# Gated norms of a hybrid decoder step: gates moved into the preceding stage, norms taken in pairs of tiles

### Which function is being tuned?

```python
def rmsnorm(x, g):
    xf = x.astype(jnp.float32)
    return xf * lax.rsqrt(jnp.mean(xf * xf, axis=-1, keepdims=True) + EPS) * g
...
    o_gla = rmsnorm(o_gla, p['gla_norm']) * jax.nn.silu(gg.reshape(b, t, GLA_HEADS, GLA_DV))
...
    o_dn = (rmsnorm(o_dn, p['dn_norm']) * jax.nn.silu(dz.reshape(dhs))).reshape(b, t, MIX_HALF)
    out = jnp.concatenate([o_sb, o_dn], axis=-1) @ p['w_out']
```

### Which lines change?

The sigmoid of the gate tiles (with its table load, and the load of the Ln and Exp table behind it) and its product with the gate move out of `gated_norm`: in layer 0 into `gla_states`, in layer 1 into `delta_sample`, there between the copy of `rows_k` and the copy of `u` on ScalarE. `delta_sample` also gets two splits of the output projection's weights, the high parts of source tiles 0 to 3 on ScalarE, and their low parts on VectorE behind the gate product. Its SyncE stream no longer waits for its stores; `out_memory_query` does so before it loads keys. In `gated_norm` the sums of squares, Ln, Exp and the last products are handed over in pairs of tiles, and the multiplication by gain and gate is done tile by tile.

```diff
--- before.py
+++ after.py
@@ -692,6 +692,7 @@
                 self.feed(sp, xq.at + SLOTS)
                 self.tile_done(sp, legs[1], 15)
                 sp.wait_ge(self.scale_ready.sem, norm.scale + 1)
+                sp.wait_ge(self.stored.sem, self.stored.count)
                 for b0 in KEY_ORDER[0:2]:
                     self.load_keys(sp, i, b0)
                 self.feed(sp, xo.at + SLOTS)
@@ -1245,6 +1246,7 @@
                 act.wait_ge(self.tensor_out.sem, self.tensor_out.at(2))
                 self.act.tell(nc.scalar.activation(kt.rearrange("p a b -> p (a b)"), self.banks(2, 2), ACT.Copy),
                               self.scalar_out)
+                self.gates_on_scalar(GG, self.EVEN_GATES)
 
                 act.wait_ge(self.tensor_out.sem, self.tensor_out.at(5))
                 self.act.step(nc.scalar.activation(self.o[:, 0:4, 0:T], self.ps[:, 0:4, :], ACT.Copy))
@@ -1283,6 +1285,7 @@
                     self.dve.tell(nc.vector.tensor_tensor(
                         kv[:, b0:b0 + 2], self.ps[:, 4 + b0 // 2, :].rearrange("p (b j e) -> p b j e", b=2, j=2),
                         k2.to_broadcast([P, 2, 2, P]), ALU.mult), self.vector_out)
+                self.gates_on_vector(dve, GG, self.EVEN_GATES)
 
             @block.gpsimd
             def _(pool):
@@ -1353,29 +1356,39 @@
                 ins.then_inc(self.tensor_out.sem, 1)
                 self.tensor_out.count += 6
 
-    def gated_norm(self, n, gate, gain, following=None):
-
-        nc, c = self.nc, self.c
+    EVEN_GATES, ODD_GATES = 13864, 6144
+
+    def gates_on_scalar(self, gate, at):
+
+        self.act.tell(self.nc.scalar.activation(self.cut(at, 4, N), self.c[:, gate:gate + 4, :], ACT.Sigmoid), self.gate_scalar)
+        self.ln_exp()
+
+    def gates_on_vector(self, dve, gate, at):
+        sg = self.cut(at, 4, N)
+        dve.wait_ge(self.gate_scalar.sem, self.gate_scalar.at(1))
+        self.dve.step(self.nc.vector.tensor_tensor(sg, sg, self.c[:, gate:gate + 4, :], ALU.mult))
+
+    def gated_norm(self, n, at, gain, following=None):
+
+
+        nc = self.nc
         o = self.o[:, n:n + 4, :]
-        sq, sg = self.cut(0, 4, N), self.cut(4 * N, 4, N)
-        r = self.cut(8 * N, 4, N)
+        sq, r, sg = self.cut(0, 4, N), self.cut(4 * N, 4, N), self.cut(at, 4, N)
         with self.stage() as block:
-            his = self.take(self.source_hi, KT if following is not None else 0)
+            his = self.take(self.source_hi, 4 if following is not None else 0)
             done = self.take(self.source_ready, 4 if following is not None else 0)
 
             @block.scalar
             def _(act):
                 for h in range(4):
                     self.act.tell(nc.scalar.activation(sq[:, h], o[:, h], ACT.Square), self.squares_ready)
-                self.act.tell(nc.scalar.activation(sg, c[:, gate:gate + 4, :], ACT.Sigmoid), self.scalar_out)
-                self.ln_exp()
-                act.wait_ge(self.tensor_out.sem, self.tensor_out.at(1))
-                self.act.step(nc.scalar.activation(r.rearrange("p h (s n) -> p (h s) n", s=2), self.ps[:, 0:8, 0:HALF],
-                                                   ACT.Ln, bias=self.eps, scale=1.0 / P))
-                self.act.tell(nc.scalar.activation(r, r, ACT.Exp, scale=-0.5), self.scalar_out)
+                for x in range(2):
+                    act.wait_ge(self.tensor_out.sem, self.tensor_out.at(x + 1))
+                    out = r[:, 2 * x:2 * x + 2]
+                    self.act.step(nc.scalar.activation(self.eight(out), self.ps[:, 4 * x:4 * x + 4, 0:HALF], ACT.Ln, bias=self.eps,
+                                                       scale=1.0 / P))
+                    self.act.tell(nc.scalar.activation(out, out, ACT.Exp, scale=-0.5), self.scalar_out)
                 if following is not None:
-                    for j in range(4):
-                        self.source_hi_tile(act, j)
                     for j in range(4):
                         act.wait_ge(self.source_ready.sem, done + j + 1)
                         self.source_hi_tile(act, 4 + j)
@@ -1387,27 +1400,28 @@
                     for s, (lo, hi) in enumerate(self.SPANS):
                         ins = nc.tensor.matmul(self.ps[:, 2 * h + s, 0:HALF], self.const("ones"), sq[:, h, lo:hi],
                                                start=True, stop=True)
-                ins.then_inc(self.tensor_out.sem, 1)
-                self.tensor_out.count += 1
+                    if h % 2:
+                        ins.then_inc(self.tensor_out.sem, 1)
+                self.tensor_out.count += 2
 
             @block.vector
             def _(dve):
-                if following is not None:
-                    self.split(dve, following.at)
-                dve.wait_ge(self.scalar_out.sem, self.scalar_out.at(1))
-                self.dve.step(nc.vector.tensor_tensor(sg, sg, c[:, gate:gate + 4, :], ALU.mult))
-                self.dve.step(nc.vector.scalar_tensor_tensor(sg, sg, self.param(gain)[:, 0:1], o, ALU.mult, ALU.mult))
-                if following is not None:
-                    self.split(dve, following.at + 1)
-                dve.wait_ge(self.scalar_out.sem, self.scalar_out.at(2))
+                for h in range(4):
+                    ins = nc.vector.scalar_tensor_tensor(sg[:, h], sg[:, h], self.param(gain)[:, 0:1], o[:, h], ALU.mult, ALU.mult)
+                self.dve.step(ins)
+                for h in range(4):
+                    if h % 2 == 0:
+                        dve.wait_ge(self.scalar_out.sem, self.scalar_out.at(h // 2 + 1))
+                    ins = nc.vector.tensor_tensor(o[:, h], sg[:, h], r[:, h], ALU.mult)
+                    if following is not None:
+                        ins.then_inc(self.source_ready.sem, 1)
                 if following is None:
-                    self.dve.step(nc.vector.tensor_tensor(o, sg, r, ALU.mult))
+                    self.dve.step(ins)
                     return
                 for j in range(4):
-                    nc.vector.tensor_tensor(o[:, j], sg[:, j], r[:, j], ALU.mult).then_inc(self.source_ready.sem, 1)
-                for j in range(KT):
                     dve.wait_ge(self.source_hi.sem, his + j + 1)
-                    self.dve.step(self.source_lo_tile(j))
+                    self.dve.step(self.source_lo_tile(4 + j))
+
 
     W_KK, W_A, W_B, W_C, W_BON, W_DL, W_DS, W_1KA, W_FREE = 0, 2080, 4160, 6240, 8320, 10400, 10432, 10464, 10468
     C_G, C_A, C_W = 0, 4, 8
@@ -3094,7 +3108,7 @@
                 sp.wait_ge(self.vector_out2.sem, self.vector_out2.at(2 * NC))
                 self.store(sp, self.d["p_delta"], st[:, NC].rearrange("p h e -> p (h e)"))
 
-    def delta_sample(self):
+    def delta_sample(self, following):
 
 
 
@@ -3118,11 +3132,12 @@
             return slice(32 * h, 32 * h + 32)
 
         with self.stage() as block:
+            his = self.take(self.source_hi, 4)
+
             @block.sync
             def _(sp):
                 sp.wait_ge(self.vector_out2.sem, self.vector_out2.at(2))
                 self.store(sp, self.d["s_delta"], ss)
-                sp.wait_ge(self.stored.sem, self.stored.count)
 
             @block.gpsimd
             def _(pool):
@@ -3169,8 +3184,11 @@
                 act.wait_ge(self.tensor_out.sem, self.tensor_out.at(1))
                 self.act.tell(nc.scalar.activation(rows_k.rearrange("p b k -> p (b k)"), self.banks(2, 2), ACT.Copy),
                               self.scalar_out)
+                self.gates_on_scalar(DZ, self.ODD_GATES)
                 act.wait_ge(self.tensor_out.sem, self.tensor_out.at(2))
                 self.act.tell(nc.scalar.activation(u, self.ps[:, 0, 0:P], ACT.Copy), self.scalar_out)
+                for t in range(4):
+                    self.source_hi_tile(act, t)
                 act.wait_ge(self.tensor_out.sem, self.tensor_out.at(3))
                 self.act.tell(nc.scalar.activation(out, self.ps[:, 0, 0:P], ACT.Copy), self.scalar_out)
                 act.wait_ge(self.tensor_out.sem, self.tensor_out.at(4))
@@ -3189,6 +3207,8 @@
                 for b0 in range(B):
                     self.dve.tell(nc.vector.tensor_tensor(ss[:, b0], ss[:, b0], decay[:, :, b0].unsqueeze(2).to_broadcast([P, 4, P]),
                                                           ALU.mult), self.vector_out)
+                for g in range(2):
+                    self.split(dve, following.at + g)
                 for half in range(2):
                     dve.wait_ge(self.tensor_out2.sem, self.tensor_out2.at(half + 1))
                     for h in range(4):
@@ -3196,6 +3216,10 @@
                         ins = nc.vector.tensor_tensor(own, own, self.ps[:, 2 * h + half, :].rearrange("p (b e) -> p b e", b=4),
                                                       ALU.add)
                     self.dve.tell(ins, self.vector_out2)
+                self.gates_on_vector(dve, DZ, self.ODD_GATES)
+                for t in range(4):
```

(8 more changed lines are left out.)

### Where does the old version spend its time?

One profiled execution on the slowest core, in us unless ns is written; L12 is line 12 of the kernel. 1 busy time (PEld: TensorE's weight loads), 2 busy tenths in 40 slices (PEclk: granted clock), 3 DMA queues, 4 the chain that ended last, 5 costly groups with the idle time before them and its releaser, 6 DMA issues. The chain is left out here.

```text
span 2222.1 us, 40379 instructions
## 1 busy us (share of the span) xinstructions
PE 2014.4 (91%) x17801; PEld 1874.3 (84%) x17801; DVE 1214.6 (55%) x1492; ACT 497.6 (22%) x836; POOL 230.9 (10%) x221
## 2 busy tenths in 40 slices
PE   7998559969979999999999989676799799999999
PEld 6997449869957999999999955465699589999999
DVE  6884664368435655554466445454674455555532
ACT  2221533242132111110021044431422321111000
POOL 3111021013001000000110011021220010000000
PEclk9998768989999999999999989777899899999999
DMA  5221100014471222232222240201243722222321
GB/s 185 86 77 61 38 20 4 4 67 142 152 303 63 90 91 88 94 107 92 77 89 92 87 155 0 86 2 44 78 160 124 303 77 86 95 94 87 108 92 64
DMA packets 52400, 209.10 MB, mean 94 GB/s; under 512 B 6450, under 2 KB 7090, under 8 KB 46258
## 3 DMA queue, kind: packets, MB, share of 16 engines
q1 hardware_dynamic: 52274, 207.30, 27.2%
HBM read 193.88 MB, written 13.40 MB: 93 GB/s over the span
## 5 line engine op out<-in xcount | busy, mean ns | idle before, releaser
L483 PE MATMUL ps<-mx_hi,w_hi 128*128 128x260 f32 x2560 | 521.4, 285 | 17.2 <-DVE w_lo L460 9.6
L483 PE MATMUL ps<-mx_hi,w_lo 128*128 128x260 f32 x2560 | 517.2, 284 | 0.0
L483 PE MATMUL ps<-mx_lo,w_hi 128*128 128x260 f32 x2560 | 516.9, 284 | 0.0
L483 PEld LDWEIGHTS ps<-mx_hi,w_hi 128*128 128x128 f32 x2560 | 396.6, 189 | 21.5 <-DVE w_lo L460 9.9
L483 PEld LDWEIGHTS ps<-mx_hi,w_lo 128*128 128x128 f32 x2560 | 396.7, 189 | 0.0
L483 PEld LDWEIGHTS ps<-mx_lo,w_hi 128*128 128x128 f32 x2560 | 395.7, 189 | 0.0
L458 DVE CAST w_hi<-w 128x1024 fp32r<-128x1024 f32 (+1 forms) x256 | 187.8, 733 | 309.3 <-PE ps L483 302.3
L460 DVE TENSOR_TENSOR w_lo<-w,w_hi 128x1024 fp32r<-128x1024 f32 (+1 forms) x256 | 330.5, 1291 | 8.8
L483 PE MATMUL ps<-hid_hi,w_hi 128*128 128x260 f32 x704 | 141.9, 283 | 0.0
L483 PE MATMUL ps<-hid_hi,w_lo 128*128 128x260 f32 x704 | 141.8, 283 | 0.0
L483 PE MATMUL ps<-hid_lo,w_hi 128*128 128x260 f32 x704 | 141.4, 282 | 0.0
(11 more groups left out here) (490 smaller groups left out, 2821.3 us busy)
## 6 DMA issues: line engine op xcount, KB each, us to landing
w<-in_w_gu SPq DMA_DIRECT2D x88, 512.0 KB, 3.6
w<-in_w_in SPq DMA_DIRECT2D x56, 512.0 KB, 3.6
w<-in_w_down SPq DMA_DIRECT2D x32, 704.0 KB, 4.0
w<-in_w_xkv SPq DMA_DIRECT2D x32, 512.0 KB, 3.7
scr<-in_mem_k SPq DMA_DIRECT2D x10, 1024.0 KB, 7.0
scr<-in_mem_v SPq DMA_DIRECT2D x10, 1024.0 KB, 14.1
w<-in_w_out SPq DMA_DIRECT2D x16, 512.0 KB, 3.7
w<-in_w_xq SPq DMA_DIRECT2D x16, 512.0 KB, 3.7
```

The costliest lines, as they stand in the source:

```text
L483: ins = nc.tensor.matmul(self.ps[:, 2 * (o % 2) + s, 0:b - a], w[:, k, :], v[:, x, a:b], start=first, stop=last)
```

### How long did it take before?

| | |
|---|---|
| time, median of 3 | 2219.06 us (2216.91 to 2221.68) |
| profiled execution: its own time / span of its trace | 2224.28 us / 2222.1 us |
| TensorE (PE) busy | 2014.4 us, 91% of the span |
| VectorE (DVE) / ScalarE (ACT) / GpSimd (POOL) busy | 1214.6 / 497.6 / 230.9 us |
| first instruction of the layer 0 norm to its last (timeline) | 232.11 to 245.71 us |
| first instruction of the layer 1 norm to its last (timeline) | 1553.95 to 1574.80 us |
| last ScalarE copy of the stage ahead of the layer 1 norm | 1549.90 to 1550.10 us |
| store of s_delta in that stage, issued | 1547.24 us |
| first matmul of the output projection of layer 1 | 1575.44 us |
| a split on VectorE: cast, then subtraction (128 x 1024) | 0.69 + 1.23 us |
| VectorE multiply of 128 x 1024, GpSimd idle / beside a GpSimd multiply | 1.23 / 2.80 us |
| that GpSimd multiply, 128 x 1024, two in a row | 5.76 us |
| granted TensorE clock, 1554.0 to 1575.4 / 1575.4 to 1578.2 / 1578.2 to 1600.0 us | 0.66 / 0.50 / 1.00 |

### What happened to the run time?

The kernel needs nearly the same time, 0.19% less.

Over 20 runs each, the changed kernel takes 2215.95 us (2212.42 to 2221.42) and the kernel before 2220.05 us (2213.60 to 2224.88). The ratio is 0.9981, with a 95% interval of 0.9973 to 0.9989: 4.1 us faster, less than half of the 9.2 forecast, and outside the range.

A forecast was written before the change was run, and what follows sets the result against it. TensorE bounds most of the kernel, but not the two norms, whose savings come off the end almost one for one. Layer 0's 2.5 and layer 1's 6.7 sum to 9.2: 2219.06 - 9.2 = 2209.9 us, range 2205.5 to 2214.5.

The forecast's parts named there:

- the 9.2 forecast: Whole kernel: net gains of 2.5 us in layer 0 and 6.7 us in layer 1, together 9.2 us.
- a cost of 1.2 us for the product beside the addition: Layer 0's GLA stage: gate product on VectorE runs beside GpSimd's 4.53 us addition, on the path; charged 1.2 us.
- The norm of layer 0: 13.6 to 9.9 us: Layer 0's norm: sums' matmuls, then a pair's Ln and Exp and two products, end it 3.7 us earlier.
- the sigmoid delays the copy of u by 2.7 us: Layer 1's sample stage: moved sigmoid costs ScalarE about 4.5 us, so the copy of u slips 2.7 us.
- the forecast was 1.7: Layer 1's sample stage: the norm behind it starts at 1555.6 instead of 1553.95, a loss of 1.7 us.
- The norm of layer 1: 20.85 to 12.5 us: Layer 1's norm: 6.1 squares and sums, 2.2 Ln and Exp, 1.3 products, 2.9 low parts; gain 8.3 us.
- In front of product stages that keep their length: Both layers: the whole 9.2 us gain lies ahead of product stages whose length stays the same.

### Why was the prediction wrong?

**The main cause.** The kernel became 4.1 us faster and not 9.2. The largest part of the shortfall is that layer 0 gave nothing: with the change in layer 0 alone the ratio was 1.0004 (0.9993 to 1.0014), and with the change in layer 1 alone 0.9981 (0.9972 to 0.9990), as with the whole change. In layer 0 the gate product that was moved onto VectorE runs beside GpSimd's addition, on which the stage's end hangs; the addition took 6.57 us instead of 4.53, and the 64 matmuls that wait for it took 6.84 us instead of 3.74. With that one product taken back into the norm stage, the addition took 4.51 us, layer 0's two stages 43.75 us instead of 47.46, and the kernel was 6.3 us faster than before (ratio 0.9966, 0.9955 to 0.9977). The rest of the shortfall, about 2 us, lies in layer 1 and in the output projection.

**The step on layer 0: a cost of 1.2 us for the product beside the addition.** This is the step that failed, in size and in what follows from it. I had the mechanism, but sized it from two multiplies in the kernel before. Measured, the addition takes 6.57 us instead of 4.53, so 2.0. VectorE's product began first (223.30 us) and kept its usual 2.33 us; GpSimd's addition, begun 0.11 later, grew by about what was left of it (2.22).

The rows behind the charge were misread. I took VectorE's first multiply (1.23 us) as done with GpSimd idle, and GpSimd's pair of multiplies (5.76 us) as the price of company. But VectorE's multiply began 0.05 us ahead of the pair. In five of the other profiles the pair began first; there it took 4.73 us, and VectorE's multiply 2.74 to 2.89. The kernel before, then the kernel after:

```profile
203.84 1.23 DVE L1264 TENSOR_TENSOR scr<-c,scr 128x1024 f32<-128x1024 f32 x1 [3.74 <-ACT scr L1239]
203.89 5.76 POOL L1293 TENSOR_TENSOR h<-h,scr 128x1024 f32<-128x1024 f32 x2 [50.34 <-DMA h<-in_state_gla]
```

```profile
206.74 4.73 POOL L1296 TENSOR_TENSOR h<-h,scr 128x1024 f32<-128x1024 f32 x2 [50.20 <-DMA h<-in_state_gla]
...
206.82 2.89 DVE L1266 TENSOR_TENSOR scr<-c,scr 128x1024 f32<-128x1024 f32 x1 [3.74 <-ACT scr L1240]
```

So whichever began second paid: the pair 1.03 us, of 1.18 that were left of VectorE's multiply, and VectorE's multiply 1.5 to 1.7 us beside the pair. The product of layer 0 begins ahead of the addition, as VectorE's multiply began ahead of the pair, and is nearly twice as long; that is why 1.2 us was too little. The Trainium skill (SBUF — State Buffer, "Who interferes with whom") says that a VectorE instruction with two inputs in SBUF contends with a GpSimd instruction that reads SBUF, that the lock on the ports they share is an exclusive one, and that the order of issue decides who is blocked; these rows and the addition's 2.04 us agree with it.

What I left out altogether is TensorE's clock. TensorE stood idle for 2.94 us until the longer addition ended, and its 64 matmuls then ran at a granted clock of 0.52 (near 1.2 GHz) and took 6.84 us instead of 3.74. With a delay in the same place made by GpSimd's own fills (2.33 us), and no VectorE work beside it, they ran at 0.62 and took 5.81. Whether the idle time itself brings the clock down is open. Around these matmuls it fell in all seven profiles, and not in the order of the gaps: 28.2 us after the stage began with a gap of 1.05 us, 31.1 us with 2.53 us, and 31.1 to 31.5 us with none. What is shown is the place of the matmuls: the delay makes the matmuls start at 28.4 us into the stage instead of 26.4, so that more of them come behind that fall. Not all of this reaches the end: the stage also waits for the store of s_gla, and never ends earlier than about 6.3 us after its issue. In the changed kernel it ends 7.83 us after it. So in this profile the stage lost 2.0 us by the addition and 1.6 by the matmuls that outlast the store, 3.6 us against the 32.6 it takes with the product elsewhere; with the change in layer 0 alone the second part was 1.3. How large that part is in other executions is open, as the clock does not fall at the same place each time: two kernels with the same code in layer 0 (the product in the norm stage; they differ only in layer 1's sigmoid, ahead of or behind the copy of u) showed the fall 28.2 and 31.2 us into the stage, and the matmuls took 5.30 and 3.63 us. (In the profile of before the stage takes 33.47 us, since GpSimd's addition started 0.8 later there, behind matmuls at a granted clock of 0.50; with only layer 1 changed the same code takes 32.59.)

**The norm of layer 0: 13.6 to 9.9 us.** It was 10.77; the forecast was 0.9 too optimistic. The sums took 6.40 us where I had taken over the 5.80 of before, and the two VectorE products 1.31 and not 1.2.

**The sample stage of layer 1: the sigmoid delays the copy of u by 2.7 us.** Right: it started 2.72 us later. The stage grew by 2.04 us where the forecast was 1.7, because most of the matmuls behind u ran at half clock (3.23 us instead of 2.07) and VectorE's additions started 0.26 later still. The forecast named the sigmoid alone as what holds the additions; with the sigmoid moved away they came only 1.7 us earlier, as the two splits are done no sooner.

**The norm of layer 1: 20.85 to 12.5 us.** It was 13.27. Two terms were too small. The sums ended 6.76 us into the norm and not 6.1: they took 6.07 us where I had taken over the 5.36 of before. And I added the second pair's Ln and Exp to the end of the sums, but ScalarE has first to do the first pair's. All four instructions follow each other without a gap, 4.5 us from the end of the first pair's sums (4.6 us into the norm), so they end at 9.1 us and not at 8.3. The two limits lie close together here: ScalarE came free 0.1 us after the sums had ended. With layer 1's sigmoid behind the copy of u the sums ended 0.6 us before ScalarE was free, and the norm took 12.89 us.

**"In front of product stages that keep their length."** Not quite so. The output projection starts at half clock and stayed there longer: over its first 4.6 us the granted clock was 0.68 in the kernel before and 0.67 with layer 0 changed alone, and 0.50 to 0.59 in the five kernels with layer 1 changed. Up to the loads of keys that stretch took 95.11 and 94.70 us where layer 1 was as before, and 95.51 to 96.12 us in those five, 0.9 us more on average (95.77 against 94.91). The Trainium skill (TensorE: Matmul & The Clock Gate, "What's actually happening") says that the slow clock is the default and activity releases it; the traces agree here, since each time the clock is 0.50 behind the idle end of the norm and rises only in the projection. In the GLA stage of the kernel before they agree less well: from 211.0 to 223.2 us TensorE was busy without a break and the clock stayed at 0.50. Why it rises later behind the shorter norm, by 0.9 to 2.2 us, is open.

**The sum.** Forecast 2.5 + 6.7 = 9.2 us. Shown by the stages: 0.1 in layer 0, 5.55 in layer 1, 0.9 given back in the projection, so 4.7; with layer 0 measured against the profile with only layer 1 changed, where its two stages take 46.66 us, it loses 0.8 and the sum is 3.8. Measured 4.1, whose interval (0.9973 to 0.9989 of 2220.05 us, so 2.4 to 6.0 us) holds both.

### What carries over to other kernels?

Before work is moved into an "idle" slot of VectorE, look at what GpSimd does in that slot: if GpSimd's instruction reads SBUF and its end is waited for, a VectorE instruction with two inputs in SBUF that begins just ahead of it costs nearly its full length there (2.0 of 2.33 us). A delay of an engine that TensorE waits for is to be priced with the clock: here 2 us of delay made the following 3.7 us of matmuls into 6.8, of which 1.6 us reached the end of the stage. When two rows seem to give the price of company, look which instruction began first. And when a chain is cut into two halves that share an engine, the second half starts when the first is through that engine, not when its own input is there.

### What did the runs show of the hardware?

In the GLA stage the granted clock fell in every profile while the 64 matmuls ran or within 1.1 us of their end, and what they took hangs on how many of them came behind the fall. All times are from the stage's first instruction:

| kernel | idle ahead of the 64 matmuls | matmuls from to | took | clock falls to 0.50 at |
|---|---|---|---|---|
| before | none | 27.2 to 30.9 us | 3.74 us | 31.5 us |
| only layer 1 changed | none | 26.5 to 30.1 us | 3.63 us | 31.1 us |
| layer 0's gate product in the norm stage, layer 1's sigmoid behind the copy of u | none | 26.5 to 30.2 us | 3.63 us | 31.2 us |
| layer 0's gate product in the norm stage | 1.05 us | 26.4 to 31.7 us | 5.30 us | 28.2 us |
| the same, with 2.33 us of GpSimd's fills ahead of its addition | 2.53 us | 29.7 to 35.5 us | 5.81 us | 31.1 us |
| only layer 0 changed | 2.83 us | 28.4 to 35.0 us | 6.61 us | 28.9 us |
| after | 2.94 us | 28.4 to 35.3 us | 6.84 us | 28.6 us |

The clock also fell with no idle time ahead of it. In the kernel after, TensorE was busy without a break from 212.95 us on, and the clock, at 1.00 since 216.6 us, went to 0.50 at 220.0 us. These are two stretches of that kernel, on both sides of the fall; the number behind the POOL column is the clock:

```profile
216.60:219.95 3.35, 3.35 (x32) 2.02 (x32) 2.67 (x8) 0.82 (x1) 0.00 (x0) 1.00 0.00 0
220.20:223.30 3.10, 3.10 (x16) 3.09 (x15) 2.76 (x4) 0.00 (x0) 0.00 (x0) 0.50 0.13 42
```

Single profiled executions differ in places that no kernel here changed: from the last load of keys in layer 1 to the first store of y it took between 431.4 and 436.3 us in seven profiles, with no order by kernel. The difference of two profiled spans is therefore no measure of a change of 4 us; the lengths of the stages that it touches are.
